# GpSimd takes a share of the activation sums, one more seven-product unit a layer, and the first two down units in turns

**Profiler page.** The page is one execution under the profiler, slowest core; times in us unless marked ns, Lnnn a source line. Parts: engine busy times, 40 slices in busy tenths (PEclk is TensorE's granted clock), DMA queues, the critical chain, the costliest instruction groups (busy, mean ns, idle before and its releaser), DMA issues.

```text
span 2492.8 us, 41837 instructions
## 1 busy us (share of the span) xinstructions
PE 2412.2 (97%) x16727; PEld 2192.9 (88%) x16727; DVE 1534.6 (62%) x2732; ACT 1046.4 (42%) x1920; POOL 496.6 (20%) x418
## 2 busy tenths in 40 slices
PE   8999999999999999999999999999999999999999
PEld 6878977797799999999977799778878999999998
DVE  4675377636755865746657743775476568567373
ACT  5454255424534533424344533553344255234242
POOL 0500022022010322413104001221310104033040
PEclk9999999999999999999999999999999999999999
DMA  8212233331132223222332022321310422232222
GB/s 266 82 35 68 75 119 104 110 92 44 35 113 75 69 67 85 77 82 79 93 102 77 18 82 62 113 85 61 97 35 18 137 67 68 78 92 61 76 81 81
DMA packets 254658, 203.30 MB, mean 82 GB/s; under 512 B 10385, under 2 KB 237699, under 8 KB 254467
## 3 DMA queue, kind: packets, MB, share of 16 engines
q1 hardware_dynamic: 247362, 197.68, 26.3%
q10 hardware_dynamic: 7104, 2.95, 0.4%
HBM read 196.51 MB, written 4.10 MB: 80 GB/s over the span
## 4 chain that ended last, share of the span: by engine, by line
PE 89%; DVE 5%; ACT 3%; issue 2%; DMA 1%; POOL 0%; SPq 0%; ACTq 0%; DVEq 0%; POOLq 0%
PE ps L1804 25%; PE ps L1698 16%; PE ps L1828 8%; PE ps L1720 8%; PE ps L1915 6%; PE ps L1929 4%; PE ps L1683 3%; PE ps L1685 3%; PE ps L1684 3%; PE ps L1963 3%; PE ps L1555 1%; PE ps L1854 1%; ACT prob L2217 1%; PE ps L1953 1%; PE ps L1871 1%
## 5 line engine op out<-in xcount | busy, mean ns | idle before, releaser
L2752 DVE TENSOR_TENSOR wlo<-raw,whi 128x512 fp32r<-128x512 f32 (+1 forms) x246 | 202.2, 824 | 217.7 <-ACT whi L2283 217.7
L2283 ACT ACTIVATE whi<-raw 128x512 fp32r<-128x512 f32 (+1 forms) x246 | 151.0, 615 | 308.6 <-PE ps L1804 217.4
L2499 DVE TENSOR_TENSOR wlo<-raw,whi 128x1024 fp32r<-128x1024 f32 (+2 forms) x136 | 169.0, 1243 | 171.7 <-ACT whi L2084 170.7
L2855 POOL TENSOR_TENSOR rstd<-smean,mhalf 128x4 f32<-128x4 f32 (+3 forms) x96 | 114.0, 1191 | 520.8 <-DVE smean L2560 520.0
L2084 ACT ACTIVATE whi<-raw 128x1024 fp32r<-128x1024 f32 (+2 forms) x136 | 139.2, 1023 | 179.7 <-PE ps L1698 116.4
L2588 DVE TENSOR_REDUCE negmax<-ps 128x1 f32<-128x640 f32 x192 | 151.1, 820 | 61.7 <-PE ps L1915 60.6
L2217 ACT ACTIVATE prob<-ps,negmax 128x640 f32<-128x640 f32 x192 | 150.5, 791 | 68.2 <-DVE negmax L2588 68.2
L1720 PE MATMUL ps<-hhi,whi 128*128 128x320 f32 x512 | 176.3, 344 | 1.5 <-issue 1.5
L1804 PE MATMUL ps<-hlo,whi 128*128 128x320 f32 x768 | 175.0, 309 | 0.0
L1804 PE MATMUL ps<-hhi,whi 128*128 128x320 f32 x768 | 175.0, 309 | 0.0
L1804 PE MATMUL ps<-hhi,wlo 128*128 128x320 f32 x768 | 174.9, 309 | 0.0
(11 more groups left out here) (320 smaller groups left out, 6201.1 us busy)
## 6 DMA issues: line engine op xcount, KB each, us to landing
raw<-in_w_up SPq DMA_DIRECT2D x88, 512.0 KB, 5.0
raw<-in_w_in SPq DMA_DIRECT2D x40, 1024.0 KB, 5.3
raw<-in_w_ada SPq DMA_DIRECT2D x29, 1024.0 KB, 5.4
raw<-in_w_down SPq DMA_DIRECT2D x32, 512.0 KB, 3.7
adaw<-in_w_ada SPq DMA_DIRECT2D x8, 1024.0 KB, 11.9
raw<-in_w_o SPq DMA_DIRECT2D x8, 1024.0 KB, 5.0
raw<-in_w_down SPq DMA_DIRECT2D x16, 384.0 KB, 3.3
raw<-in_w_branch_a SPq DMA_DIRECT2D x4, 1024.0 KB, 6.3
```

The lines of the kernel that those rows point to most:

```text
L2499: dve.tensor_tensor(dst(wlo), src, dst(whi).bitcast(F32), ALU.subtract).then_inc(S["lo_ready"], 1)
L2752: dve.tensor_tensor(ring_of(wlo, s["ring"], w), block_source(s), ring_of(whi, s["ring"], w).bitcast(F32), ALU.subtract)\
```

**Old kernel.**

- Time, median of 3 runs: 2493.87 us (2492.82 to 2495.32)
- Profiled execution: 2494.61 us, span 2492.8 us
- TensorE busy: 2412.2 us (97%)
- VectorE busy: 1534.6 us (62%)
- ScalarE busy: 1046.4 us (42%)
- GpSimd busy: 496.6 us (20%)
- TensorE on the chain that ended last: 89%
- Up and down blocks (L1804) on that chain: 25%
- Seven products (L1828) on that chain: 8%

**Reference program.**

```python
def conv_ffn(h, p):
    u = h @ p['w_up']                       # 1024 -> 2 x 2816
    up = jnp.pad(u, ((0, 0), (1, 1), (0, 0)))
    w = p['conv_w']
    u = up[:, 0:t] * w[0] + up[:, 1:t + 1] * w[1] + up[:, 2:t + 2] * w[2] + p['conv_b']
    a, gt = u[..., :D_FF], u[..., D_FF:]
    return (a * jax.nn.silu(gt)) @ p['w_down']   # 2816 -> 1024
# in trunk_layer:
h = rms_norm(x, p['norm_ffn']) * (1.0 + scale_f) + shift_f
x = x + gate_f * conv_ffn(h, p)
```

**Change tried.** Unit 3 of the first part of each layer becomes a seven-product unit. The second of the four activation sums in order of the plan, and the low parts of sums 2 and 3, are made by GpSimd in place of VectorE. The first two down units of each part run in turns (first block of unit 0, first block of unit 1, second block of unit 0, second block of unit 1), and down unit 1 accumulates in bank pair 3 in place of 2.

```diff
-SEVEN = [(4, 6), (0, 2, 4, 6), (0, 2, 4)]
+SEVEN = [(3, 4, 6), (0, 2, 4, 6), (0, 2, 4)]
...
-                units.append(dict(kind="down", seven=False, part=part, f0=f0, nf=nf, a=a, s=a % 2, blocks=blocks))
+                units.append(dict(kind="down", seven=False, part=part, f0=f0, nf=nf, a=a, s=a % 2, pair=3 if a == 1 else a % 2 * 2, blocks=blocks))
...
-        ring = [(u, i) for u in units[1:] for i in range(len(u["blocks"]))]
+        turns = []
+        for u in units[1:]:
+            if u["kind"] == "down" and u["a"] == 1:
+                d = units[u["k"] - 1]
+                turns[-1] = [(d, 0), (u, 0), (d, 1), (u, 1)]
+            else:
+                turns.append([(u, i) for i in range(len(u["blocks"]))])
+        ring = [x for turn in turns for x in turn]
...
+        old = u0
+
+        def read_out(u):
+            plan.append(down_out(u)[0])
+            read_at[u["pair"]] = tally("fm_read")
+
+        for turn in turns:
+            u = turn[0][0]
...
-            for i in range(len(u["blocks"])):
+            for i in range(len(turn)):
                 product()
...
+                elif u is not turn[-1][0] and i == 2:
+                    read_out(u)
+                    plan.append(down_out(u)[1])
+            old = turn[-1][0]
...
# VectorE
                 def tmake(s):
+                    if s["i"] == 1:
+                        return
...
                 def tsplit(s):
+                    i = s["i"]
+                    if i > 1:
+                        return
                     dve.wait_ge(S["t_hi"], n("t_hi", 1))
...
# GpSimd
+                def tmake(s):
+                    if s["i"] != 1:
+                        return
+                    pool.wait_ge(S["t_made"], n("t_made"))
+                    pool.tensor_tensor(t_made_of(2), t_made_of(1), t_made_of(2), ALU.subtract).then_inc(S["t_made"], 1)
+
+                def tsplit(s):
+                    i = s["i"]
+                    if i < 2:
+                        return
+                    pool.wait_ge(S["t_hi"], n("t_hi", 1))
+                    pool.wait_ge(S["t_lo"], n("t_lo"))
+                    pool.tensor_tensor(t_lo_of(i), t_made_of(i), t_hi_of(i).bitcast(F32), ALU.subtract).then_inc(S["t_lo"], 1)
```

More of the change, by code:

```diff
@@ L717, in product @@
             src, j, row, half, m, b, first, last = u["blocks"][i]
-            pair = 2 * u["s"] + row
+            pair = u["pair"] if u["kind"] == "down" else 2 * u["s"] + row
             fresh = i in ((0, 1, 2) if u["seven"] else (0, 2) if u["kind"] == "up" else (0,))
@@ L752, in down_out @@
         def down_out(u):
-            return [dict(step=x, l=l, s=u["s"], a=u["a"], squares=u["part"] == len(FPARTS) - 1 and not ends,
+            return [dict(step=x, l=l, s=u["s"], pair=u["pair"], a=u["a"], squares=u["part"] == len(FPARTS) - 1 and not ends,
                          **(dict(halved=True) if ends and u["part"] == len(FPARTS) - 1 and u["a"] == KD - 1 else {})) for x in ("down_out", "down_out2")]
@@ L775, in ffn_products @@
             split()
-        for k, u in enumerate(units[1:], 1):
-            old = units[k - 1]
-            final = ends and k == len(units) - 1
+        old = u0
[4 more added lines that the diff above has]
+            u = turn[0][0]
+            final = ends and u is units[-1]
             if final:
@@ L781, in ffn_products @@
             if old["kind"] == "down":
-                plan.append(down_out(old)[0])
-                read_at[2 * old["s"]] = tally("fm_read")
-            elif old["seven"] or k == 1:
+                read_out(old)
+            elif old["seven"] or old is u0:
                 conv(old, G)
@@ L2739, in down_out @@
                             dve.wait_ge(S[made], n(made))
-                            ins = dve.scalar_tensor_tensor(out=xT[:, f, a:b], in0=run(2 * s["s"], a, b), scalar=mod[:, s["l"], f + 5 * KD, int(a > 0):int(a > 0) + 1],
+                            ins = dve.scalar_tensor_tensor(out=xT[:, f, a:b], in0=run(s["pair"], a, b), scalar=mod[:, s["l"], f + 5 * KD, int(a > 0):int(a > 0) + 1],
                                                            in1=xT[:, f, a:b], op0=ALU.mult, op1=ALU.add)
@@ L2746, in down_out @@
                     dve.wait_ge(S["mod_ready"], n("mod_ready"))
-                    residual(n.turn * 2 + s["a"], 2 * s["s"], 5 * KD, s["l"])
+                    residual(n.turn * 2 + s["a"], s["pair"], 5 * KD, s["l"])
                 def fsplit(s):
@@ L2765, in tsplit @@
                 def tsplit(s):
+                    i = s["i"]
+                    if i > 1:
+                        return
                     dve.wait_ge(S["t_hi"], n("t_hi", 1))
-                    i = s["i"]
                     dve.tensor_tensor(t_lo_of(i), t_made_of(i), t_hi_of(i).bitcast(F32), ALU.subtract).then_inc(S["t_lo"], 1)
@@ L2900, in up_fin @@
                     pool.tensor_tensor(alo[:, s["a"], :], a, ahi[:, s["a"], :].bitcast(F32), ALU.subtract).then_inc(S["alo_ready"], 1)
-                do = dict(norm=norm, tick=tick, flush=flush, ostat=ostat, merge=merge, wsum=wsum_, up_fin=up_fin)
+                do = dict(norm=norm, tick=tick, flush=flush, ostat=ostat, merge=merge, tmake=tmake, tsplit=tsplit, wsum=wsum_, up_fin=up_fin)
                 walk(pool, PLAN, do, lambda s: do[s["step"]](s), n)
```

**After the run.** The edit hardly moved the run time (+0.21%).

| | time, us | against before |
|---|---|---|
| Before | 2493.78 | |
| Changed | 2499.2 (2498.18 to 2501.66) | 1.0021, 95% interval 1.0013 to 1.003 |

The change makes the kernel slower by 5.4 us, a fifth of a per cent. The spans of the two profiled executions differ by 4.6 us (2492.8 and 2497.4).

The account below looks back on a forecast made before the run. TensorE was taken to bound the feed-forward part. Saved products -3.5, waits ahead of the down products -9.0, the first seven-product unit's wait -2.0 and unit 3's stall +9.6 summed to -4.9, so 2489.0 us, range 2480 to 2498.

Parts of the forecast that it names:

- The down units in turns: Ahead of the down products: another block stands before the waiting one, so all 9.0 us of six waits go.
- The saved products: Unit 3 of the first part: seven products for four blocks save 1.76 us a layer, 3.5 us in all.
- The stall at unit 3: Unit 3's second product wants all low parts at 843.2, last made at 848.0: 4.8 us a layer, 9.6 in all.
- The waits of unit 4: First seven-product unit: its 1.0 us wait, twice, should vanish in the stall at unit 3, gaining some 2 us.
- The other side: GpSimd's queue ends four to five us later, slows VectorE: stall 9 to 10 us a layer, about 2499 us; slower 0.13.

**Why the prediction was wrong.**

**The main cause.** The change came out 5.4 us slower (2493.8 to 2499.2) because the one more seven-product unit sits at unit 3 of the first part, where its operands are not ready and its helpers not free. With the two down units in turns and nothing else the kernel took 2482.1 us; with unit 3 in seven products as well, and all sums still on VectorE, 2494.4; with GpSimd's share on top, 2499.2. So of the 17 us that ate the gain, 12.3 are unit 3 and 4.8 GpSimd's share on top of it. One part of the 17 us is the wait for all four low parts at the second product, with the half clock behind it: when each product waited only for the parts that it reads, the kernel took 2491.2 us, 8.0 less than 2499.2. The other part, 9 us, is the pace of the helpers: in that kernel unit 3 took 16.2 us and unit 4 16.5 for 12.32 us of matmuls each, with waits for the low parts of weights, where the first seven-product unit of the kernel with the turns alone took 13.6. Two things lie in this part whose shares were not measured: GpSimd's share (it cost 3.8 us with unit 3 left in four blocks) and two seven-product units in a row. That a row costs by itself is shown by a kernel with units 4, 5 and 6 in seven products, all sums on VectorE and made long before: it took 2493.4 us in place of 2482.1, and its helpers needed 16.3 to 16.5 us from one unit to the next, more than the 14.08 us of the four-block unit that the row replaced.

**The down units in turns: right, undersized.** The step said that TensorE's six waits for the last low part ahead of the down units, 9.0 us, go when another block stands ahead of the waiting one. They went, and with the turns alone the gain was 12 us (ratio 0.9954). The named waits are not all that was lost. In the third part of layer 0 before, the stretch from the last up unit to the end of the down units took 1256.13 - 1196.07 = 60.06 us for 56.32 of matmuls, 3.7 us lost, of which the list names 2.0. Most of the rest is half clock: behind that wait the mean granted clock is 0.69, and 27 matmuls take 5.5 us where 37 fit. The windows of the kernel before show it (start and end, length, busy us and instructions of TensorE, its weight loads, VectorE, ScalarE and GpSimd, granted clock, DMA share, GB/s):

```profile
915.00:917.00 2.00, 0.82 (x6) 0.55 (x4) 1.14 (x2) 0.74 (x1) 0.00 (x0) 1.00 0.00 0
917.20:920.00 2.80, 2.80 (x20) 2.80 (x21) 0.99 (x3) 0.63 (x1) 0.00 (x0) 1.00 0.00 0
...
1216.50:1222.00 5.50, 5.50 (x27) 5.50 (x28) 2.07 (x4) 1.36 (x3) 0.00 (x0) 0.69 0.24 71
```

Behind the gap in the first part (a named wait of 1.3 us) the clock stayed at 1.00, behind the one in the third part it did not.

**The saved products: right in itself, never seen.** The 1.76 us a layer that unit 3 saves in seven products were worked out rightly (12 matmuls fewer at full pace), and no kernel with one more seven-product unit came out shorter for them.

**The stall at unit 3: mechanism right, size wrong.** The step said that unit 3's second product waits for the last low part, made at 848.0, and put the stall at 4.8 us a layer. The low part was there at 849.2 and the wait was 6.5 us; TensorE also came to unit 3 0.3 us earlier than before. GpSimd was not slower than said (2.9 us for 1280 columns against an estimate of 3.2), but the last high part came 1.3 us later than before, at 846.2 and not 845.0: VectorE, whose two-input operations ran long beside GpSimd's weight sums of unit 3 (now needed a unit earlier), ended the convolution of unit 1 at 835.1 and not at 832.7; GpSimd's product and ScalarE's queue followed it. The step also left out the half clock behind the wait, 2.5 us in layer 0 and about 1.4 in layer 1. Put at 9.6 us for both layers, the stall with its half clock came to 17.1 (6.6 us between the two products and 2.5 in layer 0, 6.6 and 1.4 in layer 1).

The Trainium skill, GPSIMD Engine Reference, section 3.1 (Elementwise), gives 4497 ns against 2293 ns for a two-input operation of 2048 fp32 columns on GpSimd and VectorE, a ratio of 1.96. The trace agrees: 2.89 us against 1.48 for the same 1280 columns, ratio 1.95.

**The waits of unit 4: the step that failed.** The prediction let the 1.0 us wait of the old first seven-product unit vanish in the stall, a gain of 2.0 us, as though the helpers would catch up. They lost ground: unit 4 lost 3.3 us in layer 0 against 1.3 before, so the term of -2.0 came out as some +4. The path in the trace is this: GpSimd's weight sums for unit 4 began at 858.7, behind its split of unit 2's product, which waited for ScalarE, which waited for TensorE to free the ring of weights, and TensorE was stalled. But the stall is not what unit 4's loss hangs on. When each product waited only for the parts that it reads, the stall was gone, the weight sums began at 852.5, and unit 4 still lost 4.2 us. With unit 3 alone in seven products and unit 4 in four blocks, the stall was whole, unit 4 ran without a gap, and the kernel took 2495.9 us. Unit 4 in seven products behind it should have saved 3.5 us of that and gave 2499.2. So the row of two, with GpSimd's share in the queue, costs some 7 us of its own; the prediction had no term for it.

**The sum again.** Per term, predicted and measured from the stretches of both layers: saved products -3.5 and -3.5, turns -9.0 and -12.2, stall with half clock +9.6 and +17.1, waits of unit 4 -2.0 and +4.1. That is -4.9 against +5.5. The stall was the larger miss in us, and the waits of unit 4 went the other way than was said.

**The other side was priced.** The one sentence on the slower outcome (a stall of 9 to 10 us a layer, 2499 us) had the total that was measured, and that is in part luck. It had the last low part four to five us later, from GpSimd's queue; it came 1.2 us later, and the half clock and unit 4 made up the rest. Slower by over 0.2% was given a chance of 0.13, and the range ended at 2498.

**What to carry to other kernels.**

A faster form of a unit on the bottleneck engine is worth nothing until the helpers' time for that form is set beside it: here a unit of 12.32 us on TensorE took 16.3 to 16.5 us of its helpers when such units followed each other, and ran without a wait where a four-block unit of 14.08 us stood between two of them, as in the second and third parts. Before an operand is needed earlier, look where its last piece ends in the old trace (848.0, wanted at 842.7), and let each consumer wait for the piece that it reads (worth 8.0 us here). And time the parts of a change of several parts apart: one of the three here was worth 12 us alone, and the other two gave back 17.

**What was not expected of the hardware.**

- The clock of TensorE behind a wait. After 6.5 us of idle time the granted clock was 0.50 (1.2 GHz) for 21 matmuls in layer 0 and for about 12 in layer 1, 267 ns each in place of 147. Before, a gap with a named wait of 2.0 us in the third part was followed by a mean of 0.69, and one of 1.3 us in the first by 1.00. In these traces a wait thus cost itself and up to 2.5 us behind it. The Trainium skill, TensorE: Matmul & The Clock Gate, section "What's actually happening", says that the engine has just two clock levels, 1.2 and 2.4 GHz, and that idle time sets the lower one. The trace agrees with both: matmuls ran at 267 or 147 ns, and a mean of 0.69 is a stretch that holds both.
- VectorE and GpSimd hold each other up. In the changed kernel VectorE's third activation sum (1280 columns, 1.48 us when alone) took 2.58 us while GpSimd was at a weight sum:

```profile
825.79 1.75 POOL L2922 TENSOR_TENSOR wsum<-raw 128x512 f32<-128x512 f32 x1
...
826.30 2.58 DVE L2781 TENSOR_TENSOR hfb<-hfb,hfa 128x1280 f32<-128x1280 f32 x1
...
827.61 2.43 POOL L2922 TENSOR_TENSOR wsum<-wsum,raw 128x512 f32<-128x512 f32 x1
```

  GpSimd's first operation ends at 827.54, and from there to VectorE's end at 828.88 it is 1.34 us, close to the whole operation. GpSimd's second one, 1.30 us where it ran alone (at 860.45), took 2.43: from VectorE's end to its own at 830.04 it is 1.16 us. So each seems to have stood still while the other ran, and not to have run at half pace; the spans of GpSimd are rough, and no run was made for this alone. The Trainium skill, SBUF — State Buffer, section "SBUF: two separate sides", calls the port pair of the two engines "an exclusive lock, not a bandwidth split" where VectorE's operation has two SBUF inputs and GpSimd's reads SBUF; the trace agrees with that. Moving work from VectorE to GpSimd therefore does not take its full time off VectorE. The three operations had taken it 5.5 us in units 1 and 2; with them moved and unit 3 left in four blocks its last low part of a weight there ended 3.1 us earlier than with the turns alone (847.9 against 851.0), and in the changed kernel, where GpSimd also had unit 3's weight sums there, 0.8 us earlier than before (849.8 against 850.6).
